# Summing the squares of a head's output on VectorE ahead of one product of ones, in an 8-core decoder step

## The edit

The two chunks of squares are added on VectorE into the first one (step `mid`, new semaphore `oa`), and TensorE multiplies ones with that sum alone. Waits are added ahead of the copy of v (ScalarE) and ahead of q and the attention mask (VectorE), on the products that read the buffer's earlier content.

```diff
@@ TensorE, mid
-                    for c in range(2):
-                        pe.wait_ge(S["og"], 2 * u.n + c + 1)
-                        ins = pe.matmul(b[-1][:, 0:u.w], onesb[:, :], og[:, c, 0:u.w], start=(c == 0), stop=(c == 1))
-                    ins.then_inc(S["tm"], 1)
+                    pe.wait_ge(S["oa"], u.n + 1)
+                    pe.matmul(b[-1][:, 0:u.w], onesb[:, :], og[:, 0, 0:u.w]).then_inc(S["tm"], 1)
@@ ScalarE, proj_v
+                act.wait_ge(S["of"], u.n)
+                if u.n > 0 and units[u.n - 1].smp:
+                    act.wait_ge(S["vmd"], units[u.n - 1].sn + 1)
@@ VectorE, q
+                if u.n > 1:
+                    dve.wait_ge(S["of"], u.n - 1)
+                    if units[u.n - 2].smp:
+                        dve.wait_ge(S["osf"], 8 * units[u.n - 2].sn + 8)
@@ VectorE, att
+                dve.wait_ge(S["of"], u.n)
@@ VectorE, new step mid
+            def mid(st):
+                u = st.u
+                if u:
+                    dve.wait_ge(S["og"], 2 * u.n + 2)
+                    dve.tensor_tensor(og[:, 0, 0:u.w], og[:, 0, 0:u.w], og[:, 1, 0:u.w], ALU.add).then_inc(S["oa"], 1)
```

More of the change, by code:

```diff
@@ L1552, in vector_program @@
                   "s0": s0, "schunk": schunk, "pmm": pool_mm, "g2": g2, "q": q, "k": k_, "r": proj_r, "att": att, "d": d,
-                  "s": states, "o": o, "g": gated, "w": proj_o, "e": eighth, "gains": gains, "fturn": fturn, "fout": fout}
+                  "s": states, "o": o, "mid": mid, "g": gated, "w": proj_o, "e": eighth, "gains": gains, "fturn": fturn, "fout": fout}
             for st in steps:
```

## The computation

```python
def gla_mixer(u, S0, w_in, w_a2, b_a, norm_w, w_o):
    ...
    o, S = gla_recurrence(q, k, v, log_a, S0)            # o (B, T, 4 heads, 256)
    o = o * lax.rsqrt(jnp.mean(o * o, axis=-1, keepdims=True) + EPS)   # per-head RMS norm (f32)
    o = o.astype(u.dtype) * norm_w.reshape(GLA_HEADS, GLA_DVH)
    o = o.reshape(B, T, GLA_DV) * jax.nn.silu(r)
    return o @ w_o, S.astype(S0.dtype)
```

## Where the time went without the edit

| | before |
|---|---|
| time, median of 3 | 2757.73 us (2754.91 to 3107.28) |
| profiled execution, its own time | 2779.97 us |
| its span, slowest core | 2778.4 us (cores 2738.9 to 2778.4) |
| PE busy | 2704.6 us, 97% |
| DVE busy | 1631.9 us, 59% |
| ACT busy | 1052.4 us, 38% |
| chain of waits that ended last | PE 87%, DVE 5%, DMA 4%, ACT 3% |
| mean granted TensorE clock | 0.981 to 0.991 of full speed by core |

### One profiled run, no edit

The page is one execution under the profiler, slowest core; times in us unless marked ns, Lnnn a source line. Parts: engine busy times, 40 slices in busy tenths (PEclk is TensorE's granted clock), DMA queues, the critical chain, the costliest instruction groups (busy, mean ns, idle before and its releaser), DMA issues.

```text
span 2778.4 us, 39454 instructions; the slowest of 8 cores (2738.9 to 2778.4 us)
## 1 busy us (share of the span) xinstructions
PE 2704.6 (97%) x15780; PEld 1386.9 (50%) x15780; DVE 1631.9 (59%) x2801; ACT 1052.4 (38%) x1735; POOL 371.6 (13%) x479
## 2 busy tenths in 40 slices
PE   6989999999999999999999999999999999999998
PEld 3444455555545555544444555555544555555444
DVE  5766256566677557677457425656657766664334
ACT  5342143434554444333223214443445544432112
POOL 1020101121111011111111110112111111010110
PEclk8988899999999999999999999999999999999999
DMA  8384545887677446546555644577856644345663
GB/s 196 36 99 61 77 51 68 137 120 109 107 117 94 56 63 78 90 63 82 78 68 69 84 63 57 67 127 120 120 107 117 85 65 63 48 61 116 78 88 85
DMA packets 409618, 241.00 MB, mean 87 GB/s; under 512 B 44958, under 2 KB 398654, under 8 KB 409404
## 3 DMA queue, kind: packets, MB, share of 16 engines
q0 software_dynamic: 365936, 181.70, 52.7%
q1 hardware_dynamic: 43212, 56.56, 6.5%
q10 hardware_dynamic: 288, 0.22, 0.0%
HBM read 392.20 MB, written 28.83 MB: 152 GB/s over the span
## 4 chain that ended last, share of the span: by engine, by line
PE 87%; DVE 5%; DMA 4%; ACT 3%; issue 1%; SPq 0%; POOL 0%; DVEq 0%; ACTq 0%; POOLq 0%
PE ps L527 86%; DVE hT L547 2%; DMA fslot<-ffn_w 2%; DMA ngs<-arena 1%; ACT L535 1%; ACT arena L535 1%; ACT hT L535 1%; PE ps L531 1%; DVE arena L547 1%; DMA hT<-xin 1%; DVE arena L551 0%; DVE arena L539 0%; DVE hT L539 0%; DVE gb L539 0%; DVE xT L547 0%
## 5 line engine op out<-in xcount | busy, mean ns | idle before, releaser
L527 PE MATMUL ps<-hT,fslot 128*128 128x512 bf16 (+1 forms) x7040 | 1368.9, 353 | 31.4 <-DVE hT L547 17.5
L527 PEld LDWEIGHTS ps<-hT,fslot 128*128 128x128 bf16 x7040 | 634.8, 99 | 710.7 <-issue 72.5
L527 PE MATMUL ps<-gb,fslot 128*128 128x512 bf16 (+1 forms) x3376 | 650.3, 351 | 7.6 <-DVE gb L539 4.6
L535 ACT ACTIVATE fth<-ps 128x512 f32<-128x512 f32 (+1 forms) x440 | 231.9, 531 | 870.8 <-PE ps L527 843.4
L539 DVE TENSOR_TENSOR gb<-fth,ps 128x512 bf16<-128x512 f32 (+1 forms) x440 | 266.8, 607 | 460.2 <-PE ps L527 428.7
L568 POOL DMA_DIRECT2D fslot<-ffn_w x270 | 234.8, 871 | 1789.7 <-PE ps L527 1700.2
L527 PEld LDWEIGHTS ps<-gb,fslot 128*128 128x128 bf16 x3376 | 303.7, 98 | 324.3 <-issue 22.8
L539 DVE TENSOR_TENSOR xT<-ps,xT 128x512 f32<-128x512 f32 (+1 forms) x576 | 326.5, 608 | 120.0 <-PE ps L527 119.1
L535 ACT ACTIVATE arena<-arena 128x256 bf16<-128x256 f32 (+4 forms) x445 | 217.8, 514 | 373.8 <-DVE arena L547 127.4
L535 ACT ACTIVATE arena<-ps 128x512 f32<-128x512 f32 (+7 forms) x383 | 192.5, 529 | 257.7 <-PE ps L527 229.2
L527 PE MATMUL ps<-hT,gslot 128*128 128x512 bf16 (+1 forms) x1440 | 287.7, 348 | 2.0 <-DVE hT L539 1.5
(11 more groups left out here) (64 smaller groups left out, 1203.4 us busy)
## 6 DMA issues: line engine op xcount, KB each, us to landing
fslot<-ffn_w POOLq DMA_DIRECT2D x234, 512.0 KB, 7.7
gslot<-gla_w_in POOLq DMA_DIRECT2D x32, 512.0 KB, 8.6
arena<-sg_in SPq DMA_DIRECT2D x64, 256.0 KB, 3.0
ngs<-arena SPq DMA_DIRECT2D x64, 256.0 KB, 3.8
fslot<-ffn_w POOLq DMA_DIRECT2D x36, 384.0 KB, 6.4
y<-arena SPq DMA_DIRECT2D x17, 512.0 KB, 3.3
gslot<-gla_w_in POOLq DMA_DIRECT2D x32, 256.0 KB, 5.9
gslot<-gla_w_o POOLq DMA_DIRECT2D x16, 512.0 KB, 7.8
```

The source lines that it names most:

```text
L527: return self._fused(self.e.matmul(out, lhsT, rhs, start=start, stop=stop))
L535: return self._fused(self.e.activation(out, in_, func, bias=bias, scale=scale))
```

## Forecast, written ahead of the run

TensorE, busy 97% of the span, was taken to bound the kernel where the change acts. Removed products -7.5, stalls +14.5, other units +2, later waits -3 gave +6 us, so 2764 us, range 2750 to 2779.

## Measured

Change in run time: +0.61%.

| | before | after |
|---|---|---|
| time, median | 2757.73 us of 3 runs | 2773.66 us of 4 runs (2772.59 to 2775.3) |
| ratio after / before | | 1.0061, 95% interval 1.0043 to 1.0078 |
| span of the profiled execution, slowest core | 2778.4 us | 2771.0 us (cores 2756.6 to 2771.0) |
| PE busy, slowest core | 2704.6 us | 2662.3 us |
| DVE busy, slowest core | 1631.9 us | 1645.3 us |

The account below looks back on a forecast made before the run.

Parts of the forecast that it names:

- each product of ones is worth its slot, 7.5 us in all: Removed ones products on TensorE: 0.22 us in each of 32 prompt units, 0.06 in 8 sample units, about 7.5 us gained.
- The sum takes 0.42 us, and VectorE's added busy time is not the cost: New VectorE sum per unit: 422 ns by the nearest row; VectorE is 59% busy, so its 15 us of work cost nothing.
- a stall of 1.0 us for a prompt and about 0.85 on average: FFN step or state update right before the statistics: the sum queues behind VectorE's work, delaying TensorE 1.0 us, 0.85 taken overall.
- 17 stalled units, all at that price: Some 16 of 40 units behind an FFN step, plus a few behind a state update: 17 x 0.85 = 14.5 us lost.
- the tail case in which all 40 units have it: VectorE late behind a norm or backlog, 2 us or more in all 40 units: 2835 us; slower by over 2%, chance 0.02.
- The 23 others lose up to 0.1 us each, 2 us: Units with a projection of v before the statistics: VectorE is free, the sum slightly late, at most 0.1 us each, 2 us.
- Later waits give back 3 us: Some stalls before ones products replace waits that TensorE has later anyway: 3 us taken off the loss.
- The added waits are met already: New waits ahead of the copies: already met, since TensorE ran the awaited product earlier in its own order.

## Looking back

### Why the prediction had the right mechanism and the wrong size

The main cause of the 16.8 us: in 20 of the 40 units (a unit is one head of one token tile) TensorE, the busy engine, waits for the new sum because VectorE works in program order and has other work ahead of it. The idle time there is 22.4 us in core 4. With the sum moved forward in VectorE's order alone, the ratio fell from 1.0061 to 0.9999 (0.9965 to 1.0032); with the sum kept only in the 20 units without a wait, the kernel was faster than before, 0.9983 (0.9973 to 0.9993). The Trainium skill, page "PSUM — Partial Sum Buffer", section "Engine vs sequencer instructions", states that the queues of ScalarE, VectorE and GpSimd are strict first-in first-out; the trace agrees, with a sum whose inputs were ready by 2092.75 us and which started at 2096.62, behind the FFN's norm and the two operations of its gating.

The prediction was 2764 us, 6 us slower, and the kernel took 2773.66. Its range, 2750 to 2779, held the time, but its size was a third of what was measured. Step by step:

- **TensorE bounds the kernel where the change acts, and each product of ones is worth its slot, 7.5 us in all.** Right. One product with no sum at all, half of the squares left out of the norm, gave 0.9972 (0.9960 to 0.9983), 7.7 us. The Trainium skill, page "TensorE: Matmul & The Clock Gate", section "Single matmul latency", gives (398 + N)/2.4 ns for one product at full clock, 379 ns for 512 columns. The traces agree: medians of 379 ns before and 389 ns after. The Trainium skill, same page, section "Back-to-back issue gap", gives N/2.4 + 2.5 ns between two isolated products, 216 ns, and about 131 ns a product for a stream of pairs of weight load and product. Here each product has its own weight load, and starts were 0.22 us apart, so the measurement sides with the first figure. A wait can therefore cost up to 0.17 us more than the idle time shown: here 0.17 behind a stream of FFN products, and 0.07 in the units with an FFN step right before, where the next unit's gate product stands between.
- **The sum takes 0.42 us, and VectorE's added busy time is not the cost.** Right: 423 ns each, and VectorE's busy time rose by 14.7 us in core 4 with nothing to show for it in the 20 units without a wait.
- **Where an FFN step or a state update stands right before, a stall of 1.0 us for a prompt and about 0.85 on average.** The mechanism was right, and so was the average. Less the gain of the removed product such a prompt unit lost 0.65 us and a sample unit 0.61, so 0.87 and 0.67 gross; the two with a state update lost 0.97 net, 1.19 gross. These 14 units come to 9.5 us net and 11.6 gross, 0.83 each.
- **17 stalled units, all at that price.** This is the step that failed. There were 20, and six of them were not of that kind. At three units of each layer (the 11th, the 12th and the last) VectorE is behind with the norm's twelve operations (8.03 us in one piece) and one pair of gating operations of the FFN, or with two such pairs of 1.4 us each, and the sum, placed last, waits for all of it: 1.45 to 3.10 us net in each of the six, 11.9 us together. With the sum undone in these six units alone the kernel took 1.0013 (1.0002 to 1.0024) of the time before, so they carry about 13 of the 17 us. The prediction named this backlog, but only as the tail case in which all 40 units have it (at its 2 us a unit and less the 7.5 us that is 2830 us, not the 2835 that it gave). It should have been priced as certain in a few: in the trace of the kernel before, core 4, the norm's operations ran until 2070.06 us, and the products of ones at one of these places started at 2068.54.
- **The 23 others lose up to 0.1 us each, 2 us.** They lost nothing: there were 20, and in them the sum was done before the product's turn, so each only gained the removed product, 0.15 to 0.22 us.
- **Later waits give back 3 us.** Most of this did not come. Four stretches behind stalled units became shorter by 0.35 to 0.43 us each, 1.6 us, but others became longer; all stretches between the units together changed by -0.8 us (mean of cores 1, 3, 4, 5 and 7). The 40 differences at the units add up to 17.2 us, and the measured loss is 16.8.
- **The added waits are met already.** Right within the interval: alone they gave 0.9989 (0.9969 to 1.0009).

In the prediction's form the sum would have been -7.5 + 11.6 for the 14 units + 12.9 for the six = 17.0 us.

### What to carry to other kernels

To move work from the bounding engine to one that is 59% busy, look not at the share but at each place of use: what is in the second engine's program-order queue ahead of the new operation when the first wants its result. Price each place on its own, since a few with a backlog can carry most of the loss, here 6 of 40 with 12 to 13 of 17 us. Then put the operation in the queue where its inputs become ready rather than beside its consumer: here this took away the loss of 0.61% (ratio 0.9999) but brought no gain that shows, and TensorE waited longer for other additions of VectorE, 3.2 us in place of 0.7. Or make the change only where the queue is empty: this made it a gain of 0.17%.

### What the runs showed of the hardware

The hand-off itself was short. A product of ones that waited started 0.05 to 0.06 us after the shown end of VectorE's sum, in the FFN case (1775.96 to 1776.02) and behind the backlog (2097.04 to 2097.10). The same unit, the 11th of a layer, waited 1.5 us in some cores and 3.1 us in others, and in core 4 1.49 us in one layer and 3.14 in the other: the program alone does not fix where VectorE's queue stands when TensorE arrives.
